# Attention's slots open with the feed-forward norm and two head projections; square sums stand beside up projections; rotations in two banks by turns

### What is the reference?

```
k = rope_partial(rms_norm(hn @ w_k, k_norm))      # 2 heads of 64
q = rope_partial(rms_norm(hn @ w_q, q_norm))      # 16 heads of 64
up = causal_depthwise_conv(rms_norm(h, f_norm) @ w_up, conv_w, conv_b)
h  = h + (gelu(gate) * val) @ w_down
```

### What was edited?

`HEAD_AT`, the opening of the slot and the banks of `proj 2`, `ms` and `rot` change. No matmul, activation or vector operation is added or removed; what changes is their order and the bank in which some results lie.

```
-HEAD_AT = [1, 3, 4, 6, 7, 9, 10, 12, 13]
+HEAD_AT = [3, 4, 6, 7, 9, 10, 12, 13, 15]
...
-    def chain(n):
-        return ([("proj", s, t, n)] if n < NCH else []) + ([("ms", s, t, n - 1)] if 0 <= n - 1 < NCH else []) + (
-            [("rot", s, t, n - 2)] if 0 <= n - 2 < NCH else [])
-    plan[-1] = [("rope", s, t), ("proj", s, t, 0), ("vproj", s, t), ("proj", s, t, 1), ("ms", s, t, 0), ("ms", s, t, 1),
-                ("proj", s, t, 2)]
-    plan[0] = [("ms", s, t, 2), ("proj", s, t, 3)]
+    plan[-1] = [("rope", s, t), ("proj", s, t, 0), ("vproj", s, t), ("proj", s, t, 1), ("proj", s, t, 2)]
+    plan[0] = [("ms", s, t, 0)]
+    plan[1] = [("ms", s, t, 1)]
+    plan[2] = [("proj", s, t, 3), ("ms", s, t, 2)]
     for i in range(1, 10):
-        plan[HEAD_AT[i - 1]] = [("rot", s, t, i - 1)] + chain(3 + i)[:2 if i <= 5 else 1 if i == 6 else 0]
+        plan[HEAD_AT[i - 1]] = ([("rot", s, t, i - 1)] + ([("proj", s, t, 3 + i)] if i <= 5 else [])
+                                + ([("ms", s, t, 2 + i)] if i <= 6 else []))
...
             elif kind == "proj":
-                b = 2 if n == 2 else 4 + n % 2
+                b = 6 if n == 2 else 4 + n % 2
...
             elif kind == "ms":
-                b = 7 if n == 1 else 6
+                b = 7 if n < 3 or n % 2 else 6
...
             elif kind == "rot":
-                bk = take(7, u)
+                b = 6 if n % 2 == 0 else 7
+                bk = take(b, u)
...
-                pe.matmul(bk, rt_bf, head_s[n % 5]["qnb"], start=True, stop=True).then_inc(bank_full[7])
+                pe.matmul(bk, rt_bf, head_s[n % 5]["qnb"], start=True, stop=True).then_inc(bank_full[b])
```

### What does the profiler show before the change?

How to read it: one execution, slowest core, us unless ns; L and a number is a source line. 1 busy time by engine, 2 the same in 40 slices (tenths; PEclk the granted TensorE clock), 3 DMA queues, 4 the chain that set the end, 5 groups by cost and what they waited for, 6 DMA issues and landing times.

```text
span 3295.6 us, 56239 instructions; the slowest of 8 cores (3275.4 to 3295.6 us)
## 1 busy us (share of the span) xinstructions
PE 3058.3 (93%) x14744; PEld 1357.9 (41%) x14744; DVE 2052.7 (62%) x2868; ACT 1918.7 (58%) x3904; POOL 1464.7 (44%) x1663
## 2 busy tenths in 40 slices
PE   5398889978999999999999999999999999999999
PEld 1143334433444444444444444444444444444444
DVE  4377366562875857466685874747387684747564
ACT  3556356655672846666584664656666383666653
POOL 2839544475260634425163361525336072533422
PEclk9799999999999999999999999999999999999999
DMA  8589854798455443435455444344445444334435
GB/s 248 155 285 301 293 170 140 247 320 281 156 173 183 141 145 128 145 114 165 153 175 167 154 150 132 130 123 162 144 155 187 155 138 157 124 121 134 149 132 160
DMA packets 192241, 567.68 MB, mean 172 GB/s; under 512 B 22464, under 2 KB 32576, under 8 KB 185792
## 3 DMA queue, kind: packets, MB, share of 16 engines
q1 hardware_dynamic: 182720, 530.54, 50.3%
q10 hardware_dynamic: 9216, 33.56, 2.9%
HBM read 494.15 MB, written 69.86 MB: 171 GB/s over the span
## 4 chain that ended last, share of the span: by engine, by line
PE 65%; DVE 10%; DMA 8%; issue 7%; ACT 5%; POOL 3%; SPq 1%; ACTq 0%; DVEq 0%; POOLq 0%
PE psum L718 28%; PE psum L733 17%; PE psum L702 4%; PE psum L683 3%; PE psum L809 3%; PE psum L743 3%; DVE acc L1079 3%; DVE agv L1122 2%; DVE fxn L1049 2%; PE psum L691 2%; DMA w_up_b<-wup 1%; PE psum L675 1%; DMA stage<-w_down 1%; PE psum L793 1%; PE psum L658 1%
## 5 line engine op out<-in xcount | busy, mean ns | idle before, releaser
L718 PE MATMUL psum<-fxn,wup 128*128 128x512 bf16 x6144 | 1378.3, 381 | 50.8 <-POOL wup L1209 25.9
L718 PEld LDWEIGHTS psum<-fxn,wup 128*128 128x128 bf16 x6144 | 599.0, 98 | 800.5 <-issue 102.5
L949 ACT ACTIVATE agv<-psum,ffnc 128x512 f32<-128x512 f32 x768 | 592.3, 785 | 430.3 <-PE psum L718 344.4
L733 PE MATMUL psum<-actb,wd 128*128 128x512 bf16 x3072 | 682.2, 380 | 6.4 <-POOL wd L1209 4.1
L1122 DVE SCALAR_TENSOR_TENSOR agv<-psum,ffnc,agv 128x511 f32<-128x511 f32 x768 | 570.8, 743 | 178.6 <-ACT tails_f L953 162.2
L1126 DVE SCALAR_TENSOR_TENSOR agv<-psum,ffnc,agv 128x510 f32<-128x510 f32 x768 | 574.8, 748 | 82.0 <-DVE agv L1122 2.8
L1270 POOL TENSOR_TENSOR agv<-agv,hal 128x4 f32<-128x4 f32 x288 | 67.5, 234 | 1136.1 <-DVE agv L1122 1110.5
L1284 POOL TENSOR_TENSOR actb<-agv 128x512 bf16<-128x512 f32 x384 | 502.9, 1324 | 144.1 <-ACT agv L964 73.9
L733 PEld LDWEIGHTS psum<-actb,wd 128*128 128x128 bf16 x3072 | 295.0, 98 | 369.4 <-issue 25.0
L1041 DVE TENSOR_TENSOR h<-psum,h 128x512 f32<-128x512 f32 x256 | 174.0, 689 | 430.4 <-PE psum L733 285.0
L964 ACT ACTIVATE agv<-agv 128x512 f32<-128x512 f32 x384 | 230.6, 630 | 34.4 <-POOL agv L1270 32.0
(11 more groups left out here) (98 smaller groups left out, 3294.5 us busy)
## 6 DMA issues: line engine op xcount, KB each, us to landing
wup<-w_up_b SPq DMA_DIRECT2D x336, 512.0 KB, 3.6
wd<-w_down_b SPq DMA_DIRECT2D x224, 384.0 KB, 3.5
stage<-w_up SPq DMA_DIRECT2D x48, 1024.0 KB, 10.6
w_up_b<-wup SPq DMA_DIRECT2D x48, 512.0 KB, 11.8
stage<-w_down SPq DMA_DIRECT2D x32, 768.0 KB, 8.9
lw<-w_in_b SPq DMA_DIRECT2D x77, 256.0 KB, 3.3
lw<-w_gate_b SPq DMA_DIRECT2D x77, 256.0 KB, 4.3
lw<-w_out_b SPq DMA_DIRECT2D x56, 352.0 KB, 6.0
```

Of the source, the lines that this page charges most:

```text
L718: i = pe.matmul(bk, w[:, k, g, :], f_xn[:, k, :], start=k == 0, stop=k == KD - 1)
L733: i = pe.matmul(ps[b], wd_s[n % NWD][:, k % (NPAIR // 2), :], actb[:, k, :], start=k == 0, stop=k == NPAIR - 1)
L949: act.activation(out=acc[:, g, :], in_=ps[b], func=AF.Identity, bias=ffnc[:, l, ch, 3:4], scale=ffnc[:, l, ch, 2:3]).then_inc(facc_full)
```

### How long did it take before?

| | us |
|---|---|
| median of 3 runs | 3300.15 |
| lowest and highest run | 3298.37, 3724.76 |
| the profiled execution's own time | 3297.17 |
| its span on the slowest core (core 5) | 3295.6 |
| span of the other cores | 3275.4 to 3294.1 |

### What happened to the run time?

About level: a run takes 0.38% less time than it did.

The changed kernel takes 3292.69 us as the median of 9 runs, the kernel before 3307.19 us (9 runs on the same chips). The ratio is **0.9962, with a 95% interval of 0.9946 to 0.9977**: 12.5 us less, between 7.6 and 17.9. The profiled execution took 3291.02 us on its slowest core. The forecast was 10 us less, 3290.

The account below looks back on a forecast made before the run. TensorE was taken to bound the kernel, with a VectorE, GpSimd, ScalarE chain as late as it behind up projection 9. Gains of 7.2 + 3 + 0 = 10 us gave 3300.15 - 10 = 3290, range 3270 to 3306.

Parts of the forecast that it names:

- Which waits go: TensorE's waits: square sums' 12.6 us and most of projections' 10.1 for `qnb` go, rotations' 18.7 goes to nearly none.
- The opening: Slot 6, first square sum to first rotation: 2.8 us lost before, 0.46 after while up projection 0 waits for `fxn`.
- The chain behind step 9: Up projection 9 to release of up projection 16's bank, through ScalarE, VectorE, GpSimd: grows from 29.34 us by 1.55.
- Trainium skill's rule: Table switch costs 1.28 us load plus 1.38 drain; the prediction set it aside, since its rows show the load alone.
- The release of a bank: VectorE's release reaches a matmul about 0.25 us after the operation ends.
- slack at 1331.83: Up projection 18, slot 6, before: bank release and TensorE's arrival both at 1331.83, so no slack and chain growth is paid.
- Slots 7 and 11 were taken as slot 6: Slot 6 modelled slots 6, 7, 10, 11, 14, 15: gain 1.2 us each, 7.2 us for six.
- Slot 2: Attention slot at t = 0: up projection 0 meets the slow `fxn`; a gain of 3 us, all in the opening.
- Slot 3: Up projections wait for casts last in the slot, so earlier gains are waited away: 0, with 3 us either way.
- Full gain: Rival: the chain has more slack, waits vanish but 0.46 us; 5.9 us in seven slots, 41 us, 3259; chance 0.14.
- The slower case: Rival: chain grows 4.6 us where TensorE won 2.76; 1.8 us lost a slot, 13 us, 3313; chance 0.18.
- 7.2 + 3 + 0: Gains in us: six slots modelled on slot 6, then slot 2, then slot 3.

Follow-up runs that it names:

- square sum 8 alone: Kernel before, with only square sum 8 moved from ahead of the third gelu batch to behind it: stretch 111.40, 111.48, 111.39 us in slots 6, 10, 14, against 110.65.
- square sum 8 moved: Changed kernel, with only square sum 8 moved ahead of the third gelu batch: stretch 108.60, 108.67, 108.60 us in slots 6, 10, 14, against 109.26.
- rotation 8 moved: Changed kernel, with only rotation 8 moved from step 15 to step 13, in bank 4: stretch 108.69, 108.76, 108.68 us in slots 6, 10, 14, against 109.26.
- two-bank experiment: Kernel before, with only the rotations put into banks 6 and 7 by turns (square sums 3, 5, 7 in bank 7): stretch 110.55 us against 110.65.
- x's load cut: Kernel before, next tile's x load in slots 7 and 11 cut to 16 of 512 columns: slot 11 110.68 us from 112.0, slot 7 112.8 on seven cores.
- early catch-up: Changed kernel, with heads at steps 3, 4, 5, 6, 7, 9, 10, 12, 13: stretch 110.67 us on some cores, 112.4 on others, against 109.26.

### Why was the prediction right, point by point, and what it missed?

**Which waits go: right.** The square sums' and the rotations' waits went to nothing. Of the projections' waits for `qnb`, 5.6 of 10.1 us went, those of the opening; projection 7's stayed (0.59 us in slot 6), as worked out.

**The opening: right.** It was put at a gain of 2.3 us with 0.46 lost to the norm. From the norm's square sums to the end of up projection 0 and the 2.16 us of work then owed, slot 6 takes 1256.95 - 1245.91 + 2.16 = 13.2 us, against 1257.57 - 1241.96 = 15.6 before: 2.4. The waits for `fxn` rose by 3.1 us in all (from 8.6 us in 22 waits to 11.7 in 30), 0.4 a slot.

**The chain behind step 9: right in its length.** ScalarE was to reach up projection 10 at 6.7 us behind the end of up projection 9. The chain's rows in the changed kernel, slot 6:

```profile
1305.84 1.28 ACT L818 ACT_TABLE_LOAD   x1
...
1308.45 0.76 ACT L949 ACTIVATE agv<-psum,ffnc 128x512 f32<-128x512 f32 x1
...
1310.23 0.75 DVE L1126 SCALAR_TENSOR_TENSOR agv<-psum,ffnc,agv 128x510 f32<-128x510 f32 x1
...
1332.61 0.75 DVE L1122 SCALAR_TENSOR_TENSOR agv<-psum,ffnc,agv 128x511 f32<-128x511 f32 x1 [1.87 <-ACT tails_f L953]
```

1308.45 - 1301.74 is 6.71. The whole chain, 1301.74 to 1332.61, is 30.87 us against 29.34: 1.53 longer, where I had 1.55. The load starts and 1.29 us later the Ln (in the experiments' rows: 1306.99 and 1308.28). So the Trainium skill's rule of the page "ScalarE: Activation LUTs", section "What ACT_TABLE_LOAD costs", that a drain of 1.38 us comes on top, does not hold in any of these rows; by it the change would have lost 0.2 us a slot, and it gained 1.4.

**The release of a bank: a term mis-sized.** I let a matmul start 1.0 us after the start of the VectorE operation that frees its bank. The rows above and the timeline before them have 1310.23 and 1311.12: 0.89. The 0.25 us behind the operation's end, taken from a rotation's release, is 0.14 here. So there was 0.1 us of slack at 1331.83 in the kernel before, where the prediction has none at all, and the waits after came out at 1.67, 0.67 and 1.09 us and not 1.96, 0.8 and 1.2; in all, the up projections wait 33.3 us for their banks and not the some 40 of the forecast. The gain is 1.4 us and not 1.2 in slots 6, 10 and 14. It is also part of why square sum 8 alone cost 0.73 us and not 0.95; the other 0.1 was not traced.

**Slots 7 and 11 were taken as slot 6: the step that missed.** They gained 2.7 and 2.3 us. The timeline had the cause (a wait for up weights of 1.36 us in slot 7 and 1.04 in slot 11, on the core of the profile), and the prediction named DMA waits of `w_q` only. In slot 11, 1.35 us of the stretch was weights that came late behind the load of x; after, the load costs 0.1, and projection 7's longer wait takes 0.35 back. In slot 7 the load cost 1.0 us before and 0.4 after; the clock that fell on one core was 0.2 of the mean; and the 0.5 us by which slot 7 was longer than slot 6 besides are gone too, since without the load it now takes the same 109.26. That TensorE's wait for a bank at up projection 18 now covers most of the late weights is borne out by two runs, though not isolated. With square sum 8 moved, that wait stayed at 1.09 us, and slots 7 and 11 gained 0.6 and 0.5 us like the others; with rotation 8 moved it fell to 0.50, and the wait for weights came back.

**Slot 2: right in its size, 3.6 against 3.** On seven of eight cores the granted clock still falls in the opening: eleven matmuls of up projection 0 take 4.46 us on core 3, and nine take 2.10 on core 7, which kept its clock and has the shortest stretch, 110.5. **Slot 3: nothing, as worked out**, though the single cores lie between 135.4 and 142.8 us before and between 133.6 and 143.1 after, so less than 1 us either way would not be seen.

**The rivals.** Full gain (41 us) fell: its waits went, but the time did not follow them, and the two-bank experiment shows it without the rest of the change. The slower case fell on its size: the chain grew by 1.53 us, not by the 2.8 from which it decides; its mechanism is real, as square sum 8 alone shows with 0.73 us of loss a slot. In the sum, the forecast of 10 us was 7.2 + 3 + 0; measured in the stretches it is 10.9 (5.9 in the four slots 6, 10, 14 and 15, and 5.1 in slots 7 and 11 together), 3.6 and 0.3, which is 14.8. What is above the forecast is 2.7 us in slots 7 and 11, 0.2 in each of slots 6, 10 and 14, 0.5 in slot 15, whose stretch was 0.3 us longer than slot 6's before for a reason that was not traced, and 0.6 and 0.3 in slots 2 and 3.

### What carries over to other kernels?

A wait that is taken away pays only up to the next thing that is as late: before counting waits as gain, follow the releasing engine's own chain past the last of them and look for the place where it meets the waiting engine with no time between. In such a chain it matters where an instruction stands, not how long it is: in the slots without a load of x, 0.6 us of VectorE cost 0.6 at one step and nothing two steps earlier, and one activation that needs another table costs its loads only behind the batch that changed the table. And a gain of one slot is not a gain of all: where weights come late behind another transfer, TensorE's earlier arrival was paid back as a wait for them. A stretch between two instructions that every core repeats to 0.2 us tells parts of an edit apart that whole runs, with intervals of 10 us, can't.

### What did the runs show of the hardware that was not expected?

Short waits one behind the other can be followed by a fall of TensorE's clock. In the kernel before, with x's load cut, three waits of 0.62, 0.97 and 1.01 us were followed by matmuls at half pace (8 in 3.29 us instead of 1.89, a mean granted clock of 0.79 over 8 us, between the levels of 1.2 and 2.4 GHz) on seven of eight cores judging by the stretch, which was 1.7 us longer there; the eighth core, with the same waits, kept its clock. With x loaded it was the other way round: one core of eight lost its clock behind these waits. In the early catch-up two waits of 1.04 and 1.16 us did the same on some cores and not on others. The changed opening, with one wait of 0.25 us, never did in slots 6, 7, 10, 11 and 14. None of this was in the prediction, which counted a wait at its own length.

The load of the next x (2 MB) cost the kernel before 1.35 us in slot 11 and the changed one 0.1, with the same bytes at the same step, and with rotation 8 moved the wait for weights behind it was back at 1.5 us: what a transfer costs can't be read from its size.
